# Causal block-sparse attention inside a decoder layer: scores with queries on the partitions, exponentials transposed by DMA

**Profiler page.** The page is one execution under the profiler, slowest core; times in us unless marked ns, Lnnn a source line. Parts: engine busy times, 40 slices in busy tenths (PEclk is TensorE's granted clock), DMA queues, the critical chain, the costliest instruction groups (busy, mean ns, idle before and its releaser), DMA issues.

```text
span 1965.4 us, 27402 instructions; the slowest of 8 cores (1957.7 to 1965.4 us)
## 1 busy us (share of the span) xinstructions
PE 1776.8 (90%) x8589; PEld 833.6 (42%) x8752; DVE 878.7 (45%) x1578; ACT 614.0 (31%) x1011; POOL 246.9 (13%) x510
## 2 busy tenths in 40 slices
PE   5989999999997999999996888999999688898895
PEld 2435444444444444444444343444444434343342
DVE  0234635434254525434244774452434567744325
ACT  1114412414223342413222434241232244432412
POOL 1111211111111101111110100111111000011110
PEclk9999999999998999999997999999999899999898
DMA  9986899999997669998995335899898723258592
GB/s 180 167 144 102 126 166 159 147 164 138 160 162 128 105 133 148 148 162 138 157 164 107 64 60 115 147 147 161 139 155 147 132 33 50 44 94 142 83 175 75
DMA packets 75561, 253.88 MB, mean 129 GB/s; under 512 B 7712, under 2 KB 11808, under 8 KB 75424
## 3 DMA queue, kind: packets, MB, share of 16 engines
q0 software_dynamic: 66368, 234.91, 74.9%
q1 hardware_dynamic: 9056, 17.22, 2.9%
HBM read 478.59 MB, written 8.39 MB: 248 GB/s over the span
## 4 chain that ended last, share of the span: by engine, by line
PE 84%; DVE 6%; issue 4%; ACT 3%; DMA 3%; DVEq 0%; ACTq 0%; POOL 0%; SPq 0%; POOLq 0%
PE pb L302 57%; PE pb L367 15%; PE pb L425 3%; PE pb L516 2%; PE pb L492 2%; PE pb L518 2%; DMA outT<-xf 2%; ACT PT L669 1%; PE pb L318 1%; DVE xf L838 1%; DVE PT L895 1%; PE pb L453 1%; DMA ring<-wpk 1%; PE pb L376 1%; PE pb L380 0%
## 5 line engine op out<-in xcount | busy, mean ns | idle before, releaser
L302 PE MATMUL pb<-xb,ring 128*128 128x512 bf16 x4424 | 1000.4, 381 | 45.6 <-DMA ring<-wpk 23.2
L302 PEld LDWEIGHTS pb<-xb,ring 128*128 128x128 bf16 x4512 | 441.1, 98 | 579.4 <-issue 63.5
L974 POOL DMA_DIRECT2D ring<-wpk x432 | 228.4, 529 | 1650.2 <-PE pb L302 926.2
L787 DVE TENSOR_TENSOR hT<-scr,pb 128x512 bf16<-128x512 f32 x176 | 120.5, 687 | 423.1 <-PE pb L302 354.2
L367 PE MATMUL pb<-hT,ring 128*128 128x512 bf16 x1380 | 303.7, 379 | 1.5
L669 ACT ACTIVATE PT<-pb 128x512 bf16<-128x512 f32 (+1 forms) x320 | 166.9, 531 | 288.5 <-PE pb L492 216.2
L633 ACT ACTIVATE scr<-pb 128x512 f32<-128x512 f32 x176 | 103.8, 597 | 346.7 <-PE pb L302 338.0
L367 PEld LDWEIGHTS pb<-hT,ring 128*128 128x128 bf16 x1408 | 137.7, 98 | 166.2
L302 PE MATMUL pb<-hT,ring 128*128 128x512 bf16 x751 | 170.6, 379 | 8.6 <-DVE hT L930 7.7
L734 DVE SCALAR_TENSOR_TENSOR xf<-pb,xf 128x512 f32<-128x512 f32 x96 | 66.2, 690 | 188.5 <-PE pb L367 174.8
L597 ACT ACTIVATE scr<-xf 128x512 f32<-128x512 f32 x84 | 52.9, 630 | 272.8 <-DVE xf L734 272.8
(11 more groups left out here) (68 smaller groups left out, 1027.9 us busy)
## 6 DMA issues: line engine op xcount, KB each, us to landing
ring<-wpk POOLq DMA_DIRECT2D x336, 512.0 KB, 7.0
ring<-wpk POOLq DMA_DIRECT2D x64, 704.0 KB, 12.2
xf<-xT SPq DMA_DIRECT2D x4, 2048.0 KB, 15.7
ring<-wpk POOLq DMA_DIRECT2D x32, 256.0 KB, 5.4
outT<-xf SPq DMA_DIRECT2D x32, 256.0 KB, 8.6
xb<-xT POOLq DMA_DIRECT2D x4, 1024.0 KB, 17.5
cstf<-cst SPq DMA_DIRECT2D x1, 384.0 KB, 4.7
vecs<-vec SPq DMA_DIRECT2D x1, 48.0 KB, 1.8
```

Of the source, the lines that this page charges most:

```text
L302: ins = e.matmul(pbk[b][:, :], lhsT=ring[slot][:, k * stride + col0:k * stride + col0 + 128], rhs=rhs(k), start=(k == 0), stop=(k == nk - 1))
L787: e.tensor_tensor(out=hT[:, j, :], in0=scr_u(j)[:], in1=pbk[bank_of["U", t, w, j, 1]][:, :], op=ALU.mult).then_inc(*sig("hid", t, w, j))
L974: e.dma_start(out=ring[slot][:, 0:f], in_=src).then_inc(*landed("slot%d" % slot, gi))
```

**Starting point.**

| What | Value |
|---|---|
| profiled execution, time / span of its slowest core | 1966.96 us / 1965.4 us |
| TensorE matmul (PE) busy | 1776.8 us (90%) |
| VectorE (DVE) / ScalarE (ACT) busy | 878.7 / 614.0 us |
| 4424 matmuls of 128x512 (L302), busy in union | 1000.4 us |
| chain that ended last, PE / DVE / issue / ACT / DMA | 84 / 6 / 4 / 3 / 3% |
| DMA: weight panels of 512 KB, issue to landing | 7.0 us |
| DMA busy, mean of 16 engines, tile 0's mixer (163 to 332 us) | 0.95 |

**Task.**

```python
x = layer_norm(ALPHA*x + 0.5*swiglu(x, ffn1_w_up, ffn1_w_down))
z = x @ w_in                      # q, k, v, h, g_b, g_c, gates
# 8 heads of 128; keys in 8 blocks of 256
gate = q . mean(k block)          # a query takes its own block (causal)
                                  # and the 3 past blocks of highest gate
p = softmax(q.k * 128**-0.5 over those keys)
y_attn = (p @ v) @ w_proj_attn
y_conv = (g_b * conv3(g_c * h)) @ w_proj_conv
mix = (sigmoid(ga)*y_attn + sigmoid(gc)*y_conv) @ w_out
x = layer_norm(ALPHA*x + mix)
x = layer_norm(ALPHA*x + 0.5*swiglu(x, ffn2_w_up, ffn2_w_down))
```

**Modification.** Scores are now computed in rows of 128 queries of one head: queries on the partitions, up to 512 keys a matmul. The past-block choice (for t >= 2) and the causal triangle are added into PSUM by further matmuls as large negative numbers. VectorE takes the maximum of each chunk, ScalarE the exponential with that bias and its sum (accum_out), SyncE issues a DMA that transposes the row into the free xf buffer, and TensorE multiplies two rows at a time by V. The sums' reciprocals are spread by four f32 transposes a head (`den` is f32). Three row buffers P are there. One dense group (convolution, V, first gates) goes ahead of each of 36 steps. Sigmoid becomes Tanh of half the argument, and the convolution's scratch moves from xf to scr.

```diff
 # TensorE
-    lhsT=KT[...128 keys], rhs=hT[:, h, q0:T]                    # scores
-    lhsT=VV[:, kc, ...], rhs=PT[pi][:, q0:T]                    # values
-    lhsT=onesb[:], rhs=PT[pi][:, q0:T]                          # denominators
-    lhsT=selb[...].to_broadcast([128, 128]), rhs=identb[:]      # planes
+    for j, (k0, n) in enumerate(chunks):
+        b, before = take_bank(("S", t, i, j), nbank["s"] % 5, ("expp", t, i, j))
...
+        e.matmul(pbk[b][:, 0:n*128], lhsT=hT[:, h, s*128:(s+1)*128], rhs=KT[:, h, k0*128:(k0+n)*128], ...)
+        if choice:
+            e.matmul(pbk[b][:, 0:past*256], lhsT=selT[:, s*128:(s+1)*128],
+                     rhs=identb[:, r0:r0+past].unsqueeze(2).to_broadcast([128, past, 256]), ...)
+        if own:
+            e.matmul(pbk[b][:, (n-1)*128:n*128], lhsT=identb[:], rhs=tri[:], ...)
...
+    for kc in range(nk - 1):                                    # two rows m at a time
+        e.matmul(pbk[5][:, u*256:u*256+256], lhsT=VV[:, kc, h*128:(h+1)*128], rhs=PT(t)[:, sl:sl+2, kc, :], ...)
...
+    for i in range(4 * NH + LAG):                               # LAG = 4
+        dense_group(dense(t, i), side_bank(), ...)
...
+        m, odd = divmod(i - LAG - 1, 2)
+        if m >= 0 and odd == 0:
+            values(m)
+            if m % 2: reciprocals(m // 2)                       # 4 e.transpose of den, f32
+        if i < 4 * NH: scores(i)
 # VectorE
-    e.tensor_copy(out=plane_at(t, n), in_=pbk[6][:, :])
-    e.tensor_tensor(out=p[:, :], in0=p[:, :], in1=plane_at(t, n), op=ALU.mult)
+    e.tensor_reduce(out=out, in_=pbk[...][:, 0:n*128], axis=AX.X, op=ALU.max, negate=True)
+    if t > 0: e.tensor_reduce(out=low[:, i%8, 4:5], in_=low[:, i%8, 0:t+1], axis=AX.X, op=ALU.min)
 # ScalarE
-    e.activation(out=PT[step % 4][:, q0:T], in_=..., func=AF.Exp, scale=SCALE)
+    if i >= 3: e.wait_ge(*at("turned%d" % ((i-3) % 4), t, i-3))
+    for j, (k0, n) in enumerate(chunks):
+        e.activation(out=P[i%3][:, k0*128:(k0+n)*128], in_=..., func=AF.Exp, bias=low[:, i%8, 4:5],
+                     scale=1.0, accum_out=dens[:, h%2, s, j:j+1])
 # SyncE
+    for i in range(4 * NH):
+        e.wait_ge(*at("expp", t, i, t))
+        if i >= 4: e.wait_ge(*at("mm", "PV", t, (i-4)//2))
+        elif t > 0: ...                                         # the stores of two chunks of xf
+        e.dma_start_transpose(out=PT(t)[:, sl, 0:nk, :], in_=P[i%3][:, 0:nk*128])
```

More of the change, by code:

```diff
@@ L42, in mix @@
     def mix(t):
-        out = [(t, kind, i) for kind in ("KP", "QP", "VP") for i in range(4)]
-        out += [(t, kind, c) for c in range(8) for kind in ("CH", "CB")]
-        out += [(t, kind, c) for c in range(8) for kind in ("GA", "PP")]
+        out = [(t, kind, i) for kind in ("KP", "QP") for i in range(4)] + [(t, "VP", 0)]
+        for c in range(8):
+            out += [(t, "CH", c), (t, "CB", c)]
+            if c in (0, 2, 4):
+                out.append((t, "VP", 1 + c // 2))
+            if c >= 6:
+                out.append((t, "GA", c - 6))
+        out += [(t, "GA", 2), (t, "GA", 3)]
+        for c in range(8):
+            out.append((t, "PP", c))
+            if c + 4 < 8:
+                out.append((t, "GA", c + 4))
         return out + [(t, "WO", i) for i in range(4)]
@@ L71 @@
 NV = 96
-NCST = 128 + 128 + 512
+NCST = 128 + 128 + 32
 def _pan(W, cols):
@@ L143, in pack_cst @@
     j = np.arange(128)[None, :]
-    c[:, 128:256] = (i <= j).astype(np.float32)
-    pb = np.zeros((2, 4, 8, 8), np.float32)
+    c[:, 128:256] = np.where(j > i, np.float32(NEG), np.float32(0.0))
+    pb = np.zeros((2, 2, 8), np.float32)
     for ti in range(2):
[L147 to L150, removed]
+        for half in range(2):
+            pb[ti, half, 2 * (ti + 2) + half:] = NEG
+    c[:, 256:288] = pb.reshape(1, 32)
     return c
@@ L180 @@
 SIGNALS = ["mm", "silu", "hid", "resid", "sq", "acc", "lnd", "rstd", "xhat", "xbn", "xfn", "kt", "ks", "km", "qv", "vva", "vvd",
[L181 removed]
+           "gsel", "selt", "low", "expp", "rden", "rcp", "ao", "cvh", "halo_in", "ub", "halo_out", "tap", "co",
            "sga", "sgc", "mrg", "gy", "setup", "cons", "xbl", "xfl", "vecl", "cstl"] + \
[L183 removed]
+          ["slot%d" % i for i in range(NSLOT)] + ["st%d" % c for c in range(8)] + ["turned%d" % i for i in range(4)]
 def build_program(table):
@@ L212, in build_program @@
         identb = sb("identb", [128, 128], BF16)
-        trib = sb("trib", [128, 128], BF16)
+        tri = sb("tri", [128, 128], BF16)
         onesf = sb("onesf", [128, 128], F32)
-        onesb = sb("onesb", [128, 128], BF16)
         epst = sb("epst", [128, 2], F32)
-        scr = [sb("scr%d" % i, [128, T], F32) for i in range(NSCR)]
+        scra = sb("scra", [128, NSCR, T], F32)
+        scr = [scra[:, i, :] for i in range(NSCR)]
         acc1 = sb("acc1", [128, T], F32)
@@ L223, in build_program, with PT @@
         uhalo = sb("uhalo", [128, 8, 2], F32)
[L224 to L233, removed]
+        prow = sb("prow", [128, S], BF16)
+        P = [scra[:, 0:2, :].rearrange("p a b -> p (a b)").bitcast(BF16), prow[:],
+             scra[:, 2:4, :].rearrange("p a b -> p (a b)").bitcast(BF16)]
+        def PT(t):
+            return xf[(t + 1) % 2][:].rearrange("p a b -> p (a b)").bitcast(BF16).rearrange("p (s k q) -> p s k q", s=4, q=128)
+        sh, sa, rbc = scr[4], scr[5], nmr
+        Gm = scr[7][:, 0:256]
+        selr = scr[6].bitcast(BF16)[:, 0:512].rearrange("p (s j) -> p s j", s=4)
+        selT = sb("selT", [128, T], BF16)
+        low = sb("low", [128, 8, 5], F32)
+        dens = sb("dens", [128, 2, 4, 4], F32)
+        den = sb("den", [128, 2, 4], F32)
+        bgh = sb("bgh", [128, 16], F32)
         top8 = sb("top8", [128, 32, 8], F32)
-        selb = sb("selb", [128, 32, 8], BF16)
         ksum = sb("ksum", [128, NH, 8], F32)
@@ L265, in scr_x, with row_tiles, row_chunks, dense @@
             return scr[5 + c % 3]
-        def jobs_of(t):
-            return [(h, kc) for h in range(NH) for kc in range(4 * (t + 1))]
-        LOOK = 2
+        LAG = 4
+        def row_tiles(t, i):
+            return 4 * t + i % 4 + 1
+        def row_chunks(t, i):
+            nk = row_tiles(t, i)
+            return [(k, min(4, nk - k)) for k in range(0, nk, 4)]
+        def dense(t, i):
+            c, n = divmod(i, 4)
+            if c >= 8:
+                return ("GA", t, 1 + (i - 32) // 2, i % 2)
+            if n < 3:
+                return ("C", t, c, "hcb"[n])
+            return ("V", t, 1 + c // 2, c % 2) if c < 6 else ("GA", t, 0, c - 6)
+        def gate_scr(c, u):
+            return scr[2 * (3 - c % 4) + u]
         NORMS = [(0, 0)] + [x for t in range(NT) for x in (((t, 1), (t + 1, 0), (t, 2)) if t + 1 < NT else ((t, 1), (t, 2)))]
@@ L413, in mixer, with dense_group @@
                     group(("Q", t, h), b, slot, (h % 2) * 128, 256, xchunk, 8, gi)
[L414 to L420, removed]
+                def dense_group(key, b, freed):
+                    b, before = take_bank(key, b, freed)
+                    open_bank(before)
+                    kind = key[0]
+                    if kind == "V":
+                        gi = panel(t, "VP", key[2])
+                        slot = panel_here(gi)
                         ins = None
                         for half in range(2):
-                            sub = 2 * sp + half
+                            sub = 2 * key[3] + half
                             for k in range(8):
@@ L428, in mixer @@
                         panel_last[gi] = key
[L429 to L456, removed]
@@ L483, in emit_S @@
[L483 to L489, removed]
+                    elif kind == "GA":
+                        gi = panel(t, "GA", key[2])
+                        group(key, b, panel_here(gi), 128 * key[3], 256, xchunk, 8, gi)
+                    elif key[3] == "b":
+                        gi = panel(t, "CB", key[2])
+                        group(key, b, panel_here(gi), 0, 128, xchunk, 8, gi)
+                    else:
+                        gi = panel(t, "CH", key[2])
+                        group(key, b, panel_here(gi), 128 * "hc".index(key[3]), 256, xchunk, 8, gi)
@@ new lines, in freed_dense, with side_bank @@
+                def freed_dense(key):
+                    if key[0] == "V":
+                        return ("vva" if key[3] == 0 else "vvd", t, key[2])
+                    if key[0] == "GA":
+                        return ("sga" if key[3] == 0 else "sgc", t, key[2])
+                    return ({"h": "cvh", "c": "ub", "b": "co"}[key[3]], t, key[2])
+                side = {"n": 0}
+                def side_bank():
+                    side["n"] += 1
+                    return 6 + side["n"] % 2
@@ new lines, in mixer @@
+                for sp in range(2):
+                    key = ("V", t, 0, sp)
+                    dense_group(key, side_bank(), freed_dense(key))
+                    if t >= 2 and sp == 0:
```

(176 more changed lines are left out.)

265 lines of the change are left out of this document (102 added, 163 removed).

**After the run.** Change in run time: +2.6%.

The changed kernel is slower. Its undisturbed runs take 2020.92 and 2024.34 us against 1968.88 to 1973.04 us before; the ratio is 1.0261 (95% interval 1.0228 to 1.0294). Runs in which one die was granted a lower clock (2199 and 2272 us for the changed kernel, 2111 us for the one before) are left out of this ratio.

What follows compares the result with a forecast made beforehand. TensorE was taken to bound the kernel where the change acts, with waits between stages. The terms -20 - 25 + 15 = -30 us gave 1941 us, likeliest 1945, range 1895 to 2060 us.

Steps and rivals of the forecast that it cites:

- TensorE's own work: Where the change acts: products with ones and planes go, choice matmuls, triangles, f32 transposes and shorter value matmuls come; about -20 us.
- waits ahead of the attention: TensorE's waits of 11 us (tile 1) and 11.5 us (tiles 2, 3), and 0.94 us before each first plane; 25 us back.
- stalls between engines: In the attention, scores wait for one of five banks, so TensorE and VectorE hand over closely; 10 us added.
- tile 0, where DMA was already busy: In tile 0 the DMA engines are 0.95 busy and get transposes on top; 5 us added.
- The strongest way to the other side: Tiles 2 and 3: 12 us transposes pace rows at 4.8 us, tile 0 starves; costs 80 us, near 2050 us.
- TensorE's own f32 transposes of the reciprocals: Work added to TensorE where the change acts; an estimate of 20 us.

**Why the prediction was wrong.**

The prediction said 1945 us, 1895 to 2060, by a sum of -20 (TensorE's own work), -25 (waits ahead of the attention), +10 (stalls between engines) and +5 (tile 0, where DMA was already busy). The kernel went to 2021 us, some 50 us slower where 30 us faster was forecast. The time lay in the wide range, but the direction was missed.

**The main cause.** The DMA transposes share the DMA engines with the weight stream, and land late beside its bursts. With the transposes and the waits for them taken out the kernel took 1889 us, 132 us less than with them and 75 to 80 us less than the kernel before. It takes both streams: with the transposes and all their waits kept and the mixers' weights cut to a quarter it took 1894 us. The change thus won some 75 to 80 us and gave 132 us back.

**The step that failed** was "tile 0, where the DMA engines are 0.95 busy, gets transposes on top: 5 us". The transposes cost 33 us in tile 0 and 32, 27 and 27 us in tiles 1 to 3 (medians of eight cores), where the prediction gave them nothing; the slowest core lost 132 us in all, since the cores also drifted apart. Three things were missed:

- How much engine time they take, and in what pieces. The 35.7 MB of transposed rows went in 143,360 packets of about 250 bytes, whose times add up to about 281 us of all 16 DMA engines; as plain copies of the same bytes they went in 18,432 packets and 92 us, and the kernel took 1933 us. Where a transpose and panels ran side by side at the end of tile 0, the engines passed 348 packets of the one and 355 of the other in 7 us, 0.09 MB against 1.31 MB, so the row advanced only at the pace of the panels' 4 KB packets. In tile 3's attention the DMA share went from 0.25 to 0.99. The prediction used the plain panel as the nearest row and had no price. The Trainium skill, "DMA: Bandwidth & Descriptors", section "Latency and other measured facts", gives 261 GB/s, measured on one kernel, by which it would be an estimated 137 us. Beside the weights the traces disagree, with about 127 GB/s, and the measurement decides; in a stretch where a transpose had the engines to itself a packet took 17 ns, which would make some 155 us of the whole (230 GB/s, an estimate), near that figure.
- Order. The ring's slots are refilled in order, so GpSimd waits 17 us for one slot and then issues three 512 KB panels within 2 us, at the very place where the last row of a tile is to be turned. That row landed 16.8 us after its issue in tile 0 and TensorE stood 11.6 us; in tile 3 it landed after 24.8 us and TensorE stood 22.3 us. Four such waits at the tiles' ends make 62 of the 115 us that TensorE waited for transposed rows. With some panels held back, at each tile's end until that row had landed, it landed after 3.0 to 6.6 us, and the kernel took 1974 us, level with the kernel before (ratio 1.0031, 0.9968 to 1.0095).
- What a wait costs behind it. While TensorE stood, the granted clock fell to 0.50 (1.2 GHz), and over the mixers (all that lies between the two feed-forward parts) of tiles 1 to 3 it was 0.92 to 0.95 with transposes and 0.99 without.

**The strongest way to the other side** was named: a slow transpose. Its outcome, 2050 us, was near, but that is in part luck, since its mechanism was wrong in the main. It had every transpose at 12 us and three row buffers pacing each row of tile 3, 80 us in all; by its own rates, 4.8 us a row in place of 4.2, that pacing was worth only some 19 us in tile 3. The median landing was 6.2 us, below the 7.0 us of a panel before, and in the middle of tile 3's attention TensorE was busy 91% of the time at full clock. ScalarE did wait for row buffers, 25 times and 101 us in all, but TensorE's loss came from a few long landings: 19 waits make 115 us.

**TensorE's own work, -20 us: about right.** Without DMA transposes its busy time over the four mixers is 831 us against 864 before (medians of the cores whose matmul records are complete). Up to half of these 33 us is the clock, which went from 0.96 and 0.95 to 0.99 in tiles 2 and 3, an estimate from the busy times there. TensorE's own f32 transposes of the reciprocals, put at 20 us, took 19.8 us.

**Waits, -25 + 10 us: right in sign, too small.** Without DMA transposes TensorE's idle time in the four mixers fell from 122 to 81 us on the same cores, by 41 us net of the new stalls, where 15 were forecast. All of it is in tiles 2 and 3, where it fell from 39 to 15 and from 49 to 24 us. There the kernel before made its masks of chosen key blocks (the planes): TensorE stood 39.5 us ahead of these matmuls for VectorE to copy a plane before, and 24.9 us for the selection. The prediction had counted the second and saw the first only ahead of the first few planes. The stalls forecast at 10 us, scores waiting for a bank of PSUM, were indeed small: 9 us in all without DMA transposes, and 8 us in 150 us of tile 3's attention with them. Not foreseen were 24.0 us that TensorE, without DMA transposes, stood ahead of the reciprocals' f32 transposes for VectorE's convolution to free another bank. The kernel without transposes also lacks the waits for the stores ahead of them; but the kernel with a quarter of the mixers' weights has them, and its mixers are within 3 us of it in every tile.

What stays open: how the 85 us that pacing leaves between 1974 and 1889 us divide into the transposes' engine time and the order of issue. Plain copies without pacing took 1933 us, 88 us less than the transposes and 44 us more than no transfer at all, but the two were not run together. Nor does the sharing of packets seen at the end of tile 0 make up every long landing. At the end of tile 3, from 1782 to 1800 us, the transposes' packets were in the majority (2539 against 219 of the panels), each took some 106 ns in place of 17, and the engines moved only 80 GB/s in all; why they were so slow there was not tested.

**What to carry to other kernels.**

Before a transfer is put between two steps of compute, look at what already uses the DMA engines in that stretch, and at when it is issued: a mean share and a median landing hide the burst that the new transfer will meet. Price a transpose in DMA engine time and packets and not by its bytes; here, beside the weights, it took three times the engine time of a plain copy. Where a stream of prefetches has slack, hold it back for the transfer that the critical engine waits for.

**What the runs showed of the hardware.**

The engines' time for the same 35.7 MB, SBUF to SBUF, was about 281 us transposed (215 us with the mixers' weights at a quarter) and 92 us copied. In 7 us in which panels and a transpose both had work, the engines passed 355 packets of the one, 1.31 MB, and 348 of the other, 0.09 MB. The issue of a transpose took SyncE's queue 1.1 us at least and up to 15.0 us, in tile 3's tail with the row before it and panels still in flight, against 0.46 us in the median for the plain copy. A sum taken with the exponential costs ScalarE an extra instruction of 203 ns each. With the mixers' weights at a quarter, a transpose of up to 512 KB landed in 3.8 us in the median.
